# Second attention: the products with the values half a projection chunk later, a group's norm one unit later

## The diff under test

On TensorE `av(i - 2)` now stands in the middle of the chunk of unit i, directly in front of `turn(i - 1)`; before, the same products stood at the end of the chunk of unit i - 1. Only the last unit keeps one product at the end of its chunk. The squares of a group are taken later in the same unit on ScalarE, behind the copy of the turned weights, and `group_normalise`, `group_turn` and `group_out` come in unit 4g + 6 in place of unit 4g + 5. `group_turn` waits for the copy of the turned weights. GpSimd's order stays.

```diff
--- before.py
+++ after.py
@@ -1060,9 +1060,7 @@
             UNITS = NB * AH
             SILU_AT = {22: range(4), 30: range(4, KT)}
             for i in range(UNITS + 1):
-                g, ph = divmod(i - 5, 4)
-                if ph == 0 and 0 <= g < 7:
-                    group_squares(g)
+                g, ph = divmod(i - 6, 4)
                 if i < UNITS:
                     b, h = divmod(i, AH)
                     N = (b + 1) * P
@@ -1078,6 +1076,8 @@
                     hi(C_QKV + AHEAD)
                 if i:
                     mixed_out(i - 1)
+                if i % 4 == 1 and 5 <= i < UNITS:
+                    group_squares(i // 4 - 1)
                 for kt in SILU_AT.get(i, ())[0:1]:
                     conv_silu(kt)
                 if i == UNITS - 1:
@@ -1923,19 +1923,26 @@
                     scores(0)
                     scores(1)
 
+            def values_and_turn(i):
+
+                if i >= 2:
+                    av(i - 2)
+                turn(i - 1)
+
             pe.wait_ge(s("mods_out"), 3)
             for i in range(UNITS + 1):
                 if i < UNITS:
                     if i >= 2:
                         pe.wait_ge(s("side_out"), i - 1)
-                    project(C_SIDE + i, bank[6 + i % 2][:, :], between=(lambda kt: turn(i - 1) if kt == KT // 2 else None) if i else first_scores).then_inc(chunk_done, 1)
+                    project(C_SIDE + i, bank[6 + i % 2][:, :], between=(lambda kt: values_and_turn(i) if kt == KT // 2 else None) if i else first_scores).then_inc(chunk_done, 1)
                     if i % 2 and i + 1 < UNITS:
                         scores(i + 1)
                         scores(i + 2)
-                if 1 <= i < UNITS:
+                if i == UNITS - 1:
                     av(i - 1)
-                g, ph = divmod(i - 5, 4)
+                g, ph = divmod(i - 6, 4)
                 if ph == 0 and 0 <= g < 7:
+                    pe.wait_ge(s("amt_out"), i)
                     group_turn(g)
 
 
```

## The program it belongs to

```python
def block(args):                     # one block of 128 queries; S = 512, H = 8, Dh = 64
    qi, bi = args
    s = jnp.einsum('bqhcd,bkhcd->bchqk', qi, k) * scale
    s = jnp.where(mask, s, -jnp.inf)             # chunks of 64, causal
    p = jax.nn.softmax(s, axis=-1)
    a = p[:, 0] - lam * p[:, 1]
    return jnp.einsum('bhqk,bkhd->bqhd', a, v)
...
o = rmsnorm_2(o, g_subln) * (1.0 - lambda_init)  # over the 128 numbers of a head
```

## Where the time went without the edit

| what | value |
|---|---|
| time, median of 3 runs (lowest to highest) | 1948.21 us (1947.3 to 1949.99) |
| the profiled execution: its own time, its span | 1945.64 us, 1943.8 us |
| TensorE products busy, of the span | 1918.2 us, 99% |
| TensorE weight loads busy | 1550.6 us, 80% |
| VectorE, ScalarE, GpSimd busy | 1118.3 us (58%), 750.0 us (39%), 605.0 us (31%) |
| the attention's stretch from 1150 to 1300 us: TensorE, VectorE, ScalarE busy | 150.0 us, 92.8 us, 77.3 us |
| granted clock of TensorE, the whole execution | 0.998 |

### One profiled run, no edit

How to read it: one execution, slowest core, us unless ns; L and a number is a source line. 1 busy time by engine, 2 the same in 40 slices (tenths; PEclk the granted TensorE clock), 3 DMA queues, 4 the chain that set the end, 5 groups by cost and what they waited for, 6 DMA issues and landing times.

```text
span 1943.8 us, 25485 instructions
## 1 busy us (share of the span) xinstructions
PE 1918.2 (99%) x9282; PEld 1550.6 (80%) x9282; DVE 1118.3 (58%) x1725; ACT 750.0 (39%) x1287; POOL 605.0 (31%) x862
## 2 busy tenths in 40 slices
PE   8999999999999999999999999999999999999997
PEld 6885688888887888888888878778678888888886
DVE  7567666666767645444465356665645664444444
ACT  7436442323226222222342345457755442222222
POOL 3001049999991599600000011111011012121213
PEclk9999999999999999999999999999999999999999
DMA  6321245555552556332345343334236422333331
GB/s 171 98 52 44 65 131 173 173 177 183 171 183 77 157 168 186 115 108 87 104 120 146 112 128 115 104 99 131 76 112 202 144 78 87 104 91 99 95 96 66
DMA packets 268915, 234.42 MB, mean 121 GB/s; under 512 B 16847, under 2 KB 240466, under 8 KB 268416
## 3 DMA queue, kind: packets, MB, share of 16 engines
q1 hardware_dynamic: 248624, 165.24, 29.1%
q0 software_dynamic: 18192, 62.65, 10.0%
q10 hardware_dynamic: 2016, 5.45, 1.1%
HBM read 216.19 MB, written 12.59 MB: 118 GB/s over the span
## 4 chain that ended last, share of the span: by engine, by line
PE 95%; DVE 2%; ACT 1%; issue 0%; POOL 0%; ACTq 0%; POOLq 0%; DVEq 0%
PE bank L1242 25%; PE bank L1244 25%; PE bank L1243 25%; PE bank L1695 2%; PE bank L1691 2%; PE bank L1692 2%; PE bank L1248 2%; PE bank L1249 2%; PE bank L1887 1%; PE bank L1907 1%; PE bank L1472 1%; PE bank L2039 1%; PE bank L2056 1%; PE bank L1758 1%; PE bank L1623 1%; PE bank L1307 1%
## 5 line engine op out<-in xcount | busy, mean ns | idle before, releaser
L1242 PE MATMUL bank<-xhi,whi 128*128 128x512 f32 x1643 | 650.2, 396 | 0.2 <-DVE H L2553 0.2
L1244 PE MATMUL bank<-xhi,wlo 128*128 128x512 f32 x1643 | 640.5, 390 | 0.0
L1243 PE MATMUL bank<-xlo,whi 128*128 128x512 f32 x1643 | 639.7, 389 | 0.0
L2119 DVE TENSOR_TENSOR wlo<-stage,whi 128x1024 fp32r<-128x1024 f32 x309 | 395.9, 1293 | 198.8 <-ACT whi L615 198.1
L615 ACT ACTIVATE whi<-stage 128x1024 fp32r<-128x1024 f32 x309 | 321.3, 1051 | 394.7 <-PE bank L1244 271.7
L1242 PEld LDWEIGHTS bank<-xhi,whi 128*128 128x128 f32 x1643 | 308.7, 188 | 69.0 <-issue 5.3
L1244 PEld LDWEIGHTS bank<-xhi,wlo 128*128 128x128 f32 x1643 | 308.4, 188 | 65.3
L1243 PEld LDWEIGHTS bank<-xlo,whi 128*128 128x128 f32 x1643 | 308.8, 188 | 61.2
L2998 POOL TENSOR_TENSOR arena<-arena 128x256 f32<-128x256 f32 x252 | 216.9, 890 | 5.2
L2575 DVE TENSOR_TENSOR arena<-bank,arena 128x512 f32<-128x512 f32 x44 | 30.4, 692 | 305.8 <-PE bank L1244 304.7
L2553 DVE SCALAR_TENSOR_TENSOR H<-bank,sc,H 128x512 f32<-128x512 f32 x216 | 154.1, 744 | 49.8 <-PE bank L1244 49.5
(11 more groups left out here) (489 smaller groups left out, 2369.1 us busy)
## 6 DMA issues: line engine op xcount, KB each, us to landing
arena<-in_w_ada POOLq DMA_DIRECT2D x72, 512.0 KB, 4.0
stage<-in_w_in SPq DMA_DIRECT2D x71, 512.0 KB, 3.7
stage<-in_w_ff SPq DMA_DIRECT2D x64, 512.0 KB, 4.2
stage<-in_w_gate SPq DMA_DIRECT2D x44, 512.0 KB, 4.5
stage<-in_w_up SPq DMA_DIRECT2D x44, 512.0 KB, 3.8
stage<-in_w_down SPq DMA_DIRECT2D x44, 512.0 KB, 3.8
stage<-in_w_proj_a SPq DMA_DIRECT2D x8, 512.0 KB, 5.4
stage<-in_w_proj_b SPq DMA_DIRECT2D x8, 512.0 KB, 5.9
```

Of the source, the lines that this page charges most:

```text
L1242: mm(out, sh, mh, start=start, stop=False, **kw)
L1243: mm(out, sh, ml, start=False, stop=False, **kw)
L1244: return mm(out, sl, mh, start=False, stop=stop, **kw)
L2119: V.tensor_tensor(wlo[:, static % SPLITS, :], stage[:, static % STAGES, :], whi[:, static % SPLITS, :].bitcast(F32), ALU.subtract).then_in ...
```

## Expected

The prediction took TensorE as the bound, busy without a gap. From 1948.2 us it added 16 us for seven waits and took off 2.8 us for saved passages: about 1961.5 us, between 1955 and 1969.

## Measured

Change in run time: +1.1%.

The changed kernel takes 1968.33 us (median; 1966.05 to 1970.84) beside 1947.3 us of the kernel before in the same comparison. The ratio is 1.0114, with a 95% interval from 1.0103 to 1.0125: slower by 21 us by the medians, by 22 us by the ratio. The forecast was 1961.5 us, 13.3 us above the 1948.2 us it started from, so the direction was right and the loss was about 1.6 times as large as forecast.

A forecast was written before the change was run, and what follows sets the result against it.

The forecast's parts named there:

- TensorE is the bound here, and nothing behind absorbs a wait: In this stretch TensorE is busy without a gap, so any new wait in its order adds to the time.
- The wait: In unit 4g + 6, mid-chunk products wait for bank 5, freed by `group_normalise`: 2.3 us on average, seven groups, 16 us.
- In unit 22 the forecast had 3.3 us: Unit 22: products needed near 1267.9, normalising done at 1271.28, so TensorE waits 3.3 us.
- a chain that starts earlier: VectorE loses 0.68 us of normalising in the unit before, ScalarE its group copy; the chain may start up to 1 us earlier.
- less where blocks are short, more where they are long: How the seven waits for bank 5 were said to spread around their average of 2.3 us.
- The saving: Values and turn side by side: the passage back to the chunk paid once per unit, 0.09 us by 30 units, some 2.8 us.
- The price of a wait: On TensorE each new wait was counted at its length only: 2.3 us on average, seven groups, 16 us.

## Looking back

### Why the direction was right and the size was not

The kernel became 21 us slower (1968.33 us beside 1947.3 us), where 13.3 us were forecast. The main cause is a new wait of TensorE, seven times, for `group_normalise` to free bank 5: 15.7 us of idle time, with 5.6 us of half clock behind three of the waits. With the norm alone moved in front of the low part of the weights, the kernel took 1946.99 us beside 1945.63 before (ratio 1.0004, interval 0.9995 to 1.0013): the loss was gone.

- **TensorE is the bound here, and nothing behind absorbs a wait.** This held. Outside the groups the distance from one turn to the next changed by 0.05 us at most (the last one by 0.13 us), and the 22.9 us that the seven groups grew by appear in the span, which grew by 22.4 us.
- **The wait: 2.3 us in each of seven groups, 16 us, from the norm's place behind the low part of an even unit.** This held in mechanism and in sum: 15.7 us idle, 2.24 us on average. In unit 22 the forecast had 3.3 us, less up to 1 us for a chain that starts earlier; the exponentials there began 2.33 us after the scores, beside 3.49 us before, and the wait was 2.10 us. The spread was wider than "less where blocks are short, more where they are long": 1.44 us in the first, 4.28 us in the sixth. In the sixth VectorE was behind: its maxima started at 1309.94 us, directly after a step of the convolution and 3.19 us after the scores had started at 1306.75 us. In the seventh, with scores of the same size, this was 1.16 us, and the wait was 2.26 us. About 0.2 us around each wait were not in the sum, 1.5 us together.
- **The saving: 2.8 us, because a passage from short products back to the chunk costs 0.09 us and is paid once in place of twice.** This step failed. (30 units of 0.09 us are 2.7 us, not 2.8.) The 0.32 us between the first and the second product of the chunk, behind a turn, beside 0.23 us elsewhere in the chunk, was read as a price of the passage. It is no price on top of the short products. Take the distance from the last product of the chunk in front of a run of short ones to the second product behind it, less two ordinary distances of 0.228 us. In the kernel before this gives 0.11, 0.22, 0.33 and 0.44 us for turns of 1, 2, 3 and 4 transposes, and 0.22, 0.44, 0.67 and 0.89 us for 2, 4, 6 and 8 products with the values: 0.11 us each, and nothing left over for the change. TensorE's timeline of the kernel before, 6 products with the values:

```profile
1256.76 0.39 PE L1244 MATMUL bank<-xhi,wlo 128*128 128x512 f32 x1
1256.99 0.83 PE L1907 MATMUL bank<-arena 128*128 128x128 f32 x6
1257.57 0.48 PE L1242 MATMUL bank<-xhi,whi 128*128 128x512 f32 x1
1257.89 0.40 PE L1243 MATMUL bank<-xlo,whi 128*128 128x512 f32 x1
```

  Side by side they cost the sum, as the timeline of the changed kernel shows in a unit without a wait:

```profile
1261.98 0.39 PE L1244 MATMUL bank<-xhi,wlo 128*128 128x512 f32 x1
1262.21 0.83 PE L1907 MATMUL bank<-arena 128*128 128x128 f32 x6
1262.87 0.49 PE L1898 MATMUL bank<-ident,arena 128*128 128x128 f32 x3
1263.12 0.47 PE L1242 MATMUL bank<-xhi,whi 128*128 128x512 f32 x1
1263.43 0.39 PE L1243 MATMUL bank<-xlo,whi 128*128 128x512 f32 x1
```

  From 1256.76 to 1257.89 are 1.13 us, less 0.456 us 0.67 us. From 1261.98 to 1263.43 are 1.45 us, less 0.456 us 0.99 us for 9 short products, beside 0.33 + 0.67 = 1.00 us apart. The 0.31 us behind the turn is there as before. With the norm moved forward and one wait of 0.52 us left, the kernel was not faster than before, where a saving of 2.8 us would have shown (a ratio near 0.9989 with that wait, against a lower bound of 0.9995).
- **The price of a wait: its own length, seven times 2.3 us, and nothing more.** This step failed too, and it is the larger miss: the sum had no term for what a wait does to the products behind it. Behind three of the seven waits the granted clock was 0.50 for 3 to 5 us, and the products of the chunk came 0.43 us apart there, not 0.23 us. With TensorE kept at work on unused products in the waits, the clock stayed at 1.00 and the stretch from the first to the last turn fell from 245.19 to 239.55 us, though the norm came no sooner after its scores (in unit 26, that of the sixth wait, it began 8.4 us after them with the filling and without). The Trainium skill, page "TensorE: Matmul & The Clock Gate", Part 1, says that the array's clock is gated to one of two levels by how busy the array has lately been; the trace agrees, with 1.00 and 0.50 and nothing steady between them.

Put together: 16 of waiting less 2.8 of saving gave 13.3 us; 15.7 of waiting, 1.5 around the waits and 5.6 of half clock, less about half a microsecond elsewhere, give the 22.4 us by which the span grew. The 9.1 us between the two are the clock (5.6), the saving that did not come (2.8) and the time around the waits (1.5), less 0.3 us of waiting and half a microsecond elsewhere. The sum of the waits was sized well, in part by luck: single waits came out between 1.44 and 4.28 us, and the longest has a cause, the late VectorE, that the forecast did not have.

### What to carry to other kernels

When a consumer moves from the end of a stage into its middle, look up where its producer stands in the other engine's queue: here the norm came late only because it stood behind an operation that itself waited for another engine, and one move into that engine's idle time took all of the loss back. On a TensorE without gaps, count a new wait as more than its length: here the products behind three of seven waits ran at half clock for 3 to 5 us. And price a change of order by the distance between two ordinary products on either side of the inserted ones, not by the distance between two records at the seam.

### What was not expected of the hardware

The granted clock fell behind waits in which TensorE was idle for 1.98, 2.10 and 4.28 us, and did not fall behind waits of 1.44, 1.83, 1.83 and, the last, 2.26 us. So the length of the wait alone does not decide it in this trace; what else does was not tried. Nor did the clock fall at the same point each time. Stretches of the changed kernel around the fourth and the fifth wait, with their length, the busy us of TensorE, its weight loads, VectorE, ScalarE and GpSimd, then the granted clock, the DMA share and GB/s:

```profile
1245.00:1246.00 1.00, 0.63 (x5) 0.66 (x6) 0.89 (x5) 0.00 (x0) 0.00 (x0) 1.00 0.16 45
1246.00:1247.00 1.00, 1.00 (x7) 1.00 (x6) 1.00 (x2) 0.08 (x1) 0.00 (x0) 0.59 0.88 257
...
1279.00:1280.00 1.00, 0.86 (x8) 0.89 (x9) 0.90 (x4) 0.00 (x0) 0.00 (x0) 1.00 0.24 69
1280.00:1281.00 1.00, 1.00 (x7) 0.80 (x6) 1.00 (x2) 0.58 (x2) 0.00 (x0) 0.66 1.09 322
```

TensorE was at work again from 1245.37 and from 1279.14 us, and the clock was still 1.00 for more than half a microsecond after that before it fell. In the sixth wait it was 0.61 from 1314 to 1316 us, so it fell while TensorE still stood. In five executions of the changed kernel the mean granted clock lay between 0.994 and 0.996, beside 0.998 in the profiled execution of the kernel before, which fits a loss of this kind in each of them, though only the profiled one shows it by stretches. Short products of 128 columns in f32, transposes or products with the values, added 0.11 us each wherever they stood, with no charge for changing between them and the chunk's products.
